# VectorE's 31-tap convolution reads its input from SBUF instead of PSUM, with rounding copies on ScalarE, the first LayerNorm by halves, and split head loads

### Which function is being tuned?

```python
D_MODEL, SEQ, CTX_LEN, GRID_W, CONV_WIDTH, CONV_K = 1024, 2048, 256, 64, 512, 31

def _conv_group(cv, cg, conv_w, conv_b, conv_ln_g, conv_ln_b):
    u = cv * jax.nn.sigmoid(cg)
    u = _dwconv1d(u, conv_w, conv_b, CONV_PAD, CONV_PAD)      # 31 taps along the tokens, by channel
    return jax.nn.silu(_layer_norm(u, conv_ln_g, conv_ln_b))

def _rglru(xc, wa, ba, wx, bx, lam, h0, reverse):
    r, i = sigmoid(_block_diag(xc, wa, ba)), sigmoid(_block_diag(xc, wx, bx))
    a = jnp.exp(-RG_C * r * jax.nn.softplus(-lam))
    return _linear_scan(a, sqrt(1 - a * a) * (i * xc), h0, reverse)

# the layer (the context gives only the start states of the scans)
h = x * (1 + sc1) + sh1                                       # sh1 ... g2 from silu(c) @ w_ada + b_ada
cv, cg, rx, rg = split(h @ w_in)
y_rg = (forward(rx) + backward(rx)) * gelu(rg)                # each: 4-tap conv, then _rglru
m = concat(_conv_group(cv, cg, ...), y_rg) @ w_out
x = layer_norm(ALPHA * x + g1 * m)
x = layer_norm(ALPHA * x + g2 * conv_ffn(x * (1 + sc2) + sh2))  # up, 3x3 depthwise conv, u * gelu(g), down
```

### What does the change do?

The taps of the convolution on VectorE (L1259) read `upad`, the copy in SBUF, in place of the PSUM bank; the first tap of each group still reads PSUM. ScalarE takes over the rounding copy of the slots 6 to 8 (`FIRST_ACT_HIGH`). The first LayerNorm handles the second of the three token tiles by halves, as it did the third, and the halo is masked by halves. The parameters are loaded in two pieces, the second one after the first three weight tiles, and the second weight tile is asked for before the last piece of `w_ada0`. ScalarE's order at the head and in the turns of the LayerNorm changes in a few places (not shown).

```diff
@@ -74,13 +74,14 @@
 U_TAP, U_TAPB, U_BA, U_BX, U_LAM, U_N = 0, 4, 5, 6, 7, 8
 COLS = {}
 _at = 0
-for _name, _n in (("b_ada", 6 * KT), ("unit", NPAR_SETS * GT * U_N), ("conv", GT * CONV_K), ("conv_b", GT),
+for _name, _n in (("b_ada", 6 * KT), ("row_sum", 2), ("real_l", EDGE), ("real_r", EDGE),
+                  ("unit", NPAR_SETS * GT * U_N), ("conv", GT * CONV_K), ("conv_b", GT),
                   ("cln_g", GT), ("cln_b", GT), ("ln1_g", KT), ("ln1_b", KT), ("start", 3 * NS),
-                  ("from_f", NS + 1), ("from_b", 2), ("real_l", EDGE), ("real_r", EDGE),
-                  ("real_s", (NB - 1) * SMASK), ("ident", P), ("row_sum", 2)):
+                  ("from_f", NS + 1), ("from_b", 2), ("real_s", (NB - 1) * SMASK), ("ident", P)):
     COLS[_name] = (_at, _n)
     _at += _n
 NPAR = _at
+EARLY_PAR = COLS["conv"][0]
 TAP_N = 10
 
 
...
@@ -475,15 +477,18 @@
                     ks = slice(h * KT // 2, (h + 1) * KT // 2)
                     s.dma_start(ada0[:, i, ks], w_ada0[i][:, ks]).then_inc(ada0_in[i][h], 16)
                 if i == 0:
-                    s.dma_start(pars[:], par).then_inc(par_in, 16)
+                    s.dma_start(pars[:, :EARLY_PAR], par[:, :EARLY_PAR]).then_inc(par_in, 16)
                 elif i in WIN_AT:
                     h = WIN_AT.index(i)
                     ks = slice(h * KT // 2, (h + 1) * KT // 2)
                     if h == 1:
                         weights(0)
                     s.dma_start(x_raw[WINDOW][:, ks], x_win[:, ks]).then_inc(win_in[h], 16)
-            weights(1)
+                    if h == 1:
+                        weights(1)
             weights(2)
+            s.wait_ge(c_in, 16)
+            s.dma_start(pars[:, EARLY_PAR:], par[:, EARLY_PAR:]).then_inc(c_in, 16)
             ada(0)
             ada(1)
             for i in range(N_LAND, AT[(W_OUT, 0)]):
@@ -767,20 +772,19 @@
                     if k % 4 == 3:
                         mm.then_inc(turned, 1)
 
-            for tt in OUT_TILES[:2]:
-                for k in range(GT, KT):
-                    if tt == OUT_TILES[0]:
-                        pe.wait_ge(rg_lo, 2 * (k - GT + 1))
-                        pe.wait_ge(*low_done(AT[(W_OUT2, k - GT)]))
-                    mm = out_part(k, tt)
-                mm.then_inc(out_mm, 1)
-            for h in range(2):
-                for k in range(GT, KT):
-                    mm = out_part(k, OUT_TILES[2], (h,))
-                mm.then_inc(out_mm, 1)
-                if h == 0:
-                    pe.wait_ge(g1_ready, 1)
-                    turn(0)
+            for k in range(GT, KT):
+                pe.wait_ge(rg_lo, 2 * (k - GT + 1))
+                pe.wait_ge(*low_done(AT[(W_OUT2, k - GT)]))
+                mm = out_part(k, OUT_TILES[0])
+            mm.then_inc(out_mm, 1)
+            for tt in OUT_TILES[1:]:
+                for h in range(2):
+                    for k in range(GT, KT):
+                        mm = out_part(k, tt, (h,))
+                        if tt == OUT_TILES[2] and h == 1 and k == GT:
+                            pe.wait_ge(g1_ready, 1)
+                            turn(0)
+                    mm.then_inc(out_mm, 1)
             for h in range(2):
                 row_part(3, h, OUT_BANK[2])
             turn(1)
...
@@ -1025,6 +1029,11 @@
                 if q < NB - 1:
                     first_tap(q, [3])
                 root(u)
+                if FIRST_ACT_HIGH <= q + 2 < NB:
+                    a.wait_ge(h_ready, q + 3)
+                    a.wait_ge(rx_mm, GT * (q + 1))
+                    a.wait_ge(h_hi, q + 1)
+                    a.activation(x_split[q + 2][:, 0], x_raw[q + 2], ACT.Copy).then_inc(h_hi, 1)
                 if q == SLOT0 + 2:
                     a.wait_ge(csub, 1)
                     a.activation(conv_sq, conv, ACT.Square).then_inc(csquare, 1)
...
@@ -1218,10 +1224,15 @@
                     v.tensor_tensor(x_split[WINDOW][:, 1, k], x[:, k], x_split[WINDOW][:, 0, k].bitcast(F32),
                                     ALU.subtract).then_inc(win_lo, 1)
 
+            v.wait_ge(c_in, 32)
+            link(prep, v.tensor_scalar(conv_w, conv_w, 0.5, None, ALU.mult))
+            assert count[prep] == PREP_END
+
             def x_parts(q):
-                v.wait_ge(h_ready, q + 1)
-                v.wait_ge(rx_mm, GT if q <= SLOT0 else GT * (q - 1))
-                v.tensor_copy(x_split[q][:, 0], x_raw[q]).then_inc(h_hi, 1)
+                if q < FIRST_ACT_HIGH:
+                    v.wait_ge(h_ready, q + 1)
+                    v.wait_ge(rx_mm, GT if q <= SLOT0 else GT * (q - 1))
+                    v.tensor_copy(x_split[q][:, 0], x_raw[q]).then_inc(h_hi, 1)
                 v.wait_ge(h_hi, q)
                 v.tensor_tensor(x_split[q][:, 1], x_raw[q], x_split[q][:, 0].bitcast(F32), ALU.subtract)\
                  .then_inc(h_lo, 1)
@@ -1256,7 +1267,7 @@
                         v.wait_ge(side_sum, (SIDE_N - 1) * (g + 1))
                         v.tensor_tensor(acc, acc, side[:, g, :], ALU.add).then_inc(conv_tap, 1)
                     else:
-                        v.scalar_tensor_tensor(out=acc, in0=u_ps(g, k, WIN), scalar=conv_w[:, g, k:k + 1],
+                        v.scalar_tensor_tensor(out=acc, in0=upad[:, g, k:k + WIN], scalar=conv_w[:, g, k:k + 1],
                                                in1=acc,
                                                op0=ALU.mult, op1=ALU.add).then_inc(conv_tap, 1)
 
@@ -1500,30 +1511,25 @@
             v.wait_ge(row_spread, 1)
             gate_row(g1_row, GATE_BANK, g1_ready)
 
-            def residual(o):
-
-                bank, t = OUT_BANK[OUT_TILES[o]], tmp[o % 2]
-                v.wait_ge(out_mm, o + 1)
-                v.tensor_tensor(t.rearrange("p (h f) -> p h f", f=HALF), ps[:, bank:bank + 2, :],
-                                g1_row.rearrange("p (h f) -> p h f", f=HALF), ALU.mult).then_inc(ln_product, 1)
-                v.wait_ge(ln_product, o + 1)
-                x = x_tile[:, OUT_TILES[o], :]
+            def residual(o, half=None):
+
+                cols = halves[half] if o else slice(0, D)
+                n = 2 * o + half if o else 1
+                x, t = x_tile[:, OUT_TILES[o], cols], tmp[o % 2][:, cols]
+                bank = OUT_BANK[OUT_TILES[o]]
+                v.wait_ge(out_mm, n)
+                if o:
+                    v.tensor_tensor(t, ps[:, bank + half, :], g1_row[:, cols], ALU.mult).then_inc(ln_product, 1)
+                else:
+                    v.tensor_tensor(t.rearrange("p (h f) -> p h f", f=HALF), ps[:, bank:bank + 2, :],
+                                    g1_row.rearrange("p (h f) -> p h f", f=HALF), ALU.mult).then_inc(ln_product, 1)
+                v.wait_ge(ln_product, n)
                 v.tensor_tensor(x, x, t, ALU.add).then_inc(ln_sum, 1)
-                v.wait_ge(ln_sum, o + 1)
-                for h in range(2):
-                    link(ln_step, v.bn_stats(stats[:, o % 2, h, :], x[:, halves[h]]))
-                v.bn_aggr(moments[:, o, :], stats[:, o % 2]).then_inc(ln_moments, 1)
-
-            def last_residual_half(h):
-
-                t, x = tmp[0][:, halves[h]], x_tile[:, OUT_TILES[2], halves[h]]
-                v.wait_ge(out_mm, 3 + h)
-                v.tensor_tensor(t, ps[:, OUT_BANK[OUT_TILES[2]] + h, :], g1_row[:, halves[h]], ALU.mult)\
-                 .then_inc(ln_product, 1)
-                v.wait_ge(ln_product, 3 + h)
-                v.tensor_tensor(x, x, t, ALU.add).then_inc(ln_sum, 1)
-                v.wait_ge(ln_sum, 3 + h)
-                link(ln_step, v.bn_stats(stats[:, 0, h, :], x))
+                v.wait_ge(ln_sum, n)
+                for h in range(2) if half is None else (half,):
+                    link(ln_step, v.bn_stats(stats[:, o % 2, h, :], x_tile[:, OUT_TILES[o], halves[h]]))
+                if half != 0:
+                    v.bn_aggr(moments[:, o, :], stats[:, o % 2]).then_inc(ln_moments, 1)
 
             def scales(o):
 
@@ -1561,12 +1567,12 @@
             v.wait_ge(tok_in, 16)
             v.wait_ge(g1_ready, 1)
             residual(0)
+            residual(1, 0)
             scales(0)
-            residual(1)
-            last_residual_half(0)
+            residual(1, 1)
+            residual(2, 0)
             scales(1)
-            last_residual_half(1)
-            v.bn_aggr(moments[:, 2, :], stats[:, 0]).then_inc(ln_moments, 1)
+            residual(2, 1)
             scales(2)
             for half in range(2):
                 v.wait_ge(ln_hat, 2 + half)
...
@@ -1734,16 +1741,18 @@
             for i in range(2):
                 low(first + i)
             halo = h2f[0]
-            g.wait_ge(h2_affine, KT)
-            for i, real in enumerate((real_l[:, PAD:], real_r[:, 0:HALO])):
-                t = halo[:, :, i * HALO:(i + 1) * HALO]
-                g.tensor_tensor(t, t, real.unsqueeze(1).broadcast_to([P, KT, HALO]), ALU.mult).then_inc(halo_step, 1)
+            for half in range(2):
```

(26 more changed lines are left out.)

### What does the profiler show before the change?

How to read it: one execution, slowest core, us unless ns; L and a number is a source line. 1 busy time by engine, 2 the same in 40 slices (tenths; PEclk the granted TensorE clock), 3 DMA queues, 4 the chain that set the end, 5 groups by cost and what they waited for, 6 DMA issues and landing times.

```text
span 601.8 us, 8546 instructions; the slowest of 8 cores (596.9 to 601.8 us)
## 1 busy us (share of the span) xinstructions
PE 549.2 (91%) x3118; PEld 488.2 (81%) x3118; DVE 482.0 (80%) x906; ACT 325.6 (54%) x527; POOL 316.7 (53%) x205
## 2 busy tenths in 40 slices
PE   5688999999898999888699699999999999999992
PEld 3258888978898899786477499999999999999981
DVE  1533699999998999999997778777677776776876
ACT  2133567239898978798723844444444444454441
POOL 0014689835763244115011796757657657666465
PEclk7568999989999999999699799999999999999997
DMA  8979995402323371352948045443543444444411
GB/s 251 326 249 286 293 296 181 167 1 85 134 66 142 107 268 48 106 176 70 266 158 291 0 142 175 153 149 126 161 148 122 158 141 139 141 140 139 134 79 70
DMA packets 23482, 94.53 MB, mean 157 GB/s; under 512 B 2704, under 2 KB 2832, under 8 KB 21136
## 3 DMA queue, kind: packets, MB, share of 16 engines
q1 hardware_dynamic: 22432, 90.31, 45.9%
q10 hardware_dynamic: 1008, 3.67, 2.1%
HBM read 92.92 MB, written 1.05 MB: 156 GB/s over the span
## 4 chain that ended last, share of the span: by engine, by line
PE 45%; DVE 35%; ACT 7%; DMA 6%; issue 4%; POOL 2%; SPq 1%; POOLq 0%; DVEq 0%; ACTq 0%
PE ps L567 30%; DVE work L1259 9%; PE ps L797 8%; DVE work L1272 5%; PE ps L742 5%; DMA work<-w_ada 4%; DVE work L1602 4%; DVE work L1315 3%; ACT work L905 2%; DVE work L1294 2%; DMA work<-w_mix 2%; DVE work L1301 2%; DVE work L1305 2%; DVE x L1226 1%; DVE x L1224 1%
## 5 line engine op out<-in xcount | busy, mean ns | idle before, releaser
L1677 POOL TENSOR_TENSOR ring<-work,ring 128x1024 fp32r<-128x1024 f32 x82 | 197.1, 2416 | 203.3 <-ACT ring L855 137.8
L567 PE MATMUL ps<-x,ring 128*128 128x384 f32 (+1 forms) x1344 | 247.1, 343 | 5.2 <-POOL ring L1677 3.4
L567 PEld LDWEIGHTS ps<-x,ring 128*128 128x128 f32 x1344 | 240.8, 191 | 12.4 <-issue 6.9
L1602 DVE SCALAR_TENSOR_TENSOR work<-ps,work 128x252 f32<-128x252 f32 (+1 forms) x352 | 167.1, 480 | 55.8 <-ACT work L1118 45.5
L567 PE MATMUL ps<-x,keep 128*128 128x260 f32 (+2 forms) x864 | 113.3, 290 | 5.8 <-DVE work L1272 5.0
L567 PEld LDWEIGHTS ps<-x,keep 128*128 128x128 f32 x864 | 110.1, 188 | 7.9 <-issue 6.9
L855 ACT ACTIVATE ring<-work 128x1024 fp32r<-128x1024 f32 x82 | 86.3, 1054 | 33.6 <-DMA work<-w_mix 17.5
L1698 POOL TENSOR_SCALAR work<-work,mod 128x260 f32<-128x260 f32 x64 | 54.0, 857 | 50.1 <-DMA work<-x_slot 50.1
L1118 ACT ACTIVATE work<-ps,work 128x256 f32<-128x256 f32 x44 | 25.0, 567 | 74.8 <-PE ps L567 74.8
L1259 DVE SCALAR_TENSOR_TENSOR work<-ps,pars,work 128x384 f32<-128x384 f32 x100 | 55.2, 608 | 0.8
L692 PE MATMUL ps<-work 128*128 128x256 f32 (+2 forms) x176 | 45.9, 414 | 7.4 <-DVE work L1272 7.4
(11 more groups left out here) (181 smaller groups left out, 542.6 us busy)
## 6 DMA issues: line engine op xcount, KB each, us to landing
work<-w_up SPq DMA_DIRECT2D x44, 512.0 KB, 3.9
work<-w_ada SPq DMA_DIRECT2D x32, 512.0 KB, 10.2
work<-w_mix SPq DMA_DIRECT2D x24, 512.0 KB, 8.1
work<-w_down SPq DMA_DIRECT2D x22, 512.0 KB, 3.3
work<-x_slot SPq DMA_DIRECT2D x8, 1040.0 KB, 6.5
work<-w_ada SPq DMA_DIRECT2D x8, 1024.0 KB, 18.6
work<-gate ACTq DMA_DIRECT2D x7, 512.0 KB, 4.4
work<-rows SPq DMA_DIRECT2D x2, 1024.0 KB, 6.8
```

What stands on the lines that cost most here:

```text
L567: mm = pe.matmul(dst, w[:, a, k * P:(k + 1) * P], x[:, b, k, lo:lo + n], start=k == 0 and i == 0, stop=k == KT - 1 and i == 2)
L1602: v.scalar_tensor_tensor(out=part, in0=z_of(p, s)[:, dr:dr + OWN // GRID_W, at:at + w], scalar=tap_w[:, p, s, k:k + 1], in1=part, op0=ALU. ...
L1677: g.tensor_tensor(hi[:, 1], land[LAND_OF[i]], hi[:, 0].bitcast(F32), ALU.subtract)\
```

### What were the times without the change?

| | |
|---|---|
| time, median of 3 runs | 603.76 us (603.41 to 604.46) |
| the profiled execution | 603.6 us, span of its slowest core 601.8 us, of the others 596.9 to 601.8 |
| TensorE, VectorE, ScalarE, GpSimd busy | 549.2, 482.0, 325.6, 316.7 us |
| the chain that ended last | TensorE 45%, VectorE 35%, ScalarE 7%, DMA 6%, issue 4%, GpSimd 2% |
| share of that chain in the convolution's taps (L1259) | 9% |
| the taps on VectorE | 100 instructions from 65.2 to 141.8 us, 601 to 623 ns each |
| VectorE's four adds of `side` (L1257) | 1343 ns in the mean |
| VectorE's rounding copies of the slots (L1224) | 8, 1296 ns in the mean |
| GpSimd's modulation of one block (L1698), at 115.4 us | 8 instructions in 4.6 us |
| wait for w_mix on the chain before the first tap | 10.4 us, to 63.1 us |
| first LayerNorm, from its first residual to the first FFN product | 318.7 to 342.5 us |

### What did the forecast say?

The prediction took VectorE to set the pace from 65 to 142 us, with lost time not made up later. Its terms, 38 + 4 - 5.5 - 3.9 - 2 = 31 us slower, gave 634 us, range 618 to 650.

### Did it help?

Run time went up by 4.5%.

The change makes the kernel slower: 631.55 us in the median of 9 runs beside 604.21 us for the kernel before (10 runs), a ratio of 1.0451 with a 95% interval of 1.0436 to 1.0465, or 27.3 us. The profiled execution took 630.8 us, with a span of 629.0 us on its slowest core and of 624.7 to 629.0 us on all. The prediction was 634 us (618 to 650). One of the 9 runs, with cores 4 to 7 at granted clocks of 0.79 to 0.82, took 676 us and is left out of the ratio; four of the experiments ran on a chip that slowed every execution, the kernel before to 640.89 us (median of 7), and their times are read against that.

The account below looks back on a forecast made before the run.

Parts of the forecast that it names:

- VectorE sets the pace, and what it loses isn't made up: Convolution, 65 to 142 us: 100 steps almost without a gap; from 154 us on VectorE is busy 167.5 of 176 us.
- GpSimd gets in between any two steps: Convolution steps with both operands in SBUF: VectorE stands still for all of each GpSimd run; 38 us added.
- the strongest case for the other side: Convolution: back-to-back VectorE steps keep GpSimd out, only gains of 5.5, 3.9 and 2 us stay, about 593 us; faster: 0.05.
- 38 + 4 us for GpSimd's work: Convolution: 38 us added by GpSimd's busy time, an estimated 4 us more where the 16 last steps meet the modulations.
- 5.5 us gained because a step from SBUF is shorter: Convolution's 100 steps: 553 ns each from SBUF instead of 608 ns from PSUM, saving 5.5 us of VectorE work.
- 3.9 us from three copies on ScalarE: Three rounding copies of 1.3 us each go from VectorE to ScalarE, a gain of 3.9 us.
- 2 us from the norm by halves and the head loads: Before the convolution: both together gain an estimated 2 us, its start hanging on weights of the same total bytes.
- the sum of +31 us: Whole kernel: 38 + 4 - 5.5 - 3.9 - 2 = 31 us slower, for 634 us.

### Why was the prediction right, and which of its terms were off?

**The main cause.** The changed kernel is 27.3 us slower because VectorE's 100 convolution steps, once both operands lie in SBUF, stand still while GpSimd runs its subtractions and adds. The stage of the steps (from the start of the first to the start of the last) grew from 76.1 to 107.6 us. With GpSimd's instructions cut to 8 columns and the steps still reading SBUF it took 75.3 us, with GpSimd's short adds whole 85.1 us. With the steps reading PSUM and the same cut to 8 columns it took 73.5 us, so the read from SBUF is not slow in itself. With the read put back to PSUM and all else of the change kept, the kernel took 601.6 us beside 604.8, instead of 631.6 beside 604.2.

The Trainium skill has a rule for this on its page "SBUF — State Buffer", section "Who interferes with whom": a VectorE instruction with two SBUF inputs contends with a GpSimd instruction that reads SBUF, and one with at most one SBUF input, outside the 2-port perf modes, doesn't. The traces agree with it: the steps that read PSUM take 601 to 623 ns under the same GpSimd work, those that read SBUF up to 2765 ns.

**VectorE sets the pace, and what it loses isn't made up: right.** The stage grew by 31.5 us. The kernel lost 27.3 us although the other changes gain 3.7 us (measured with the read put back), so the read cost it 31.0 us. VectorE was busy for 170.6 of the 180 us behind it.

**GpSimd gets in between any two steps: right for nearly all, not for any two.** The prediction took this from one pair of instructions behind the stage, where each side waited for the other. In the stage a step of 0.63 us took 2.66 us beside a subtraction, and 1.25 us beside an add. What it named as the strongest case for the other side, that steps back to back keep GpSimd out, does occur, but once on each core: one subtraction of 2.4 us took 6.2 us, as seven VectorE instructions went through ahead of it, and with GpSimd's instructions cut to 8 columns one of them took 7.0 to 10.6 us. In the changed kernel this saved nothing, since the subtraction then held the next step like the others did (2.76 us instead of 0.60). What lets GpSimd in at one place and not at another was not tried, so it was in part luck that the rule held for nearly all.

**38 + 4 us for GpSimd's work: too much.** The whole stage grew by 31.5 us. The 38 us were taken as GpSimd's full busy time, and not all of it holds VectorE: a subtraction of 2.4 us pushes it back by 2.03 us and an add of 1.0 to 1.2 us by 0.62 us. So 16 adds made 9.8 us and 11 subtractions 22.5 us. The modulations (GpSimd's scaling of the tokens of the context and the slots) were priced at 4 us; with the rest of GpSimd's work cut, SBUF and PSUM reads lay 1.8 us apart in the stage, modulations included. It was GpSimd that paid there: eight modulations took 9.6 us instead of 4.6.

**5.5 us gained because a step from SBUF is shorter: wrong.** The prediction set the step from PSUM (a multiply with an add, 608 ns) against an addition of two SBUF operands (553 ns), that is, two different instructions. The undisturbed step takes 601 ns from either memory, and with GpSimd's work cut the SBUF steps were the slower ones, with 621 against 609 ns in the mean. The Trainium skill's page "VectorE: DVE Perf Modes", section "The TRN2 errata — SBUF-src ops pay a fixed extra latency per instruction", has 58 cycles of fixed cost from SBUF and 120 from PSUM. At the page's 0.96 GHz that would be an estimated 65 ns less per step and 6.5 us in all; these runs show none of it for an instruction that reads one operand from PSUM and one from SBUF, and the measurement decides.

**3.9 us from three copies on ScalarE: fits.** From the last step to the first residual of the LayerNorm 3.6 us went away (176.9 to 173.3 us), and 3.7 us with the read put back (173.2 us). The copies were not tried alone. **2 us from the norm by halves and the head loads: too much.** The first step starts at 63.6 us before and at 63.7 us after, so the new order of the loads gained nothing there, and the stretch from the LayerNorm's first residual to ScalarE's first tap of the FFN took 29.7 instead of 30.0 us.

The two oversized terms, some 10 us too much loss and 7 us too much gain, cancel for the most part. That is luck: the sum of +31 us came nearer to the measured 27.3 us than its parts did.

### What carries over to other kernels?

Before an operand of a long run of VectorE instructions is moved from PSUM to SBUF, look at what GpSimd does at that time: with one of two operands in PSUM the two engines ran side by side here, and with both in SBUF each GpSimd subtraction of 1024 columns took 2.0 us from VectorE, each add of 384 columns 0.6 us, and each modulation of 260 columns an estimated 0.15 us (steps of 0.61 and 0.75 us by turns). Price such a collision by a pair of rows of the same kernel in which both engines wait, per instruction, not by an engine's busy time. Price an instruction by rows of the same operation: a plain addition with both operands in SBUF took 553 ns, the multiply with an add 601 ns at the shortest, with its multiplied operand in SBUF as in PSUM.

### What did the runs show of the hardware that was not expected?

- One multiply-add step of 384 columns takes 601 ns at the shortest with its first operand in PSUM or in SBUF; no saving.
- A waiting VectorE step ends 0.43 us after the GpSimd instruction that held it, although alone it takes 0.63 us, so the two together take less than the sum of their durations. Which part of the step is over by then wasn't tried.
- VectorE's steps can keep GpSimd out. Beside steps from SBUF an addition of 8 columns, 0.20 us beside steps from PSUM, took 8.75 us while 15 steps of 0.61 us went through, and a subtraction of 2.4 us took 6.19 us.
- GpSimd's modulations, 0.57 us each before (eight in 4.6 us), took 1.2 us each beside steps from SBUF, which took 0.61 and 0.75 us by turns.
- TensorE had next to nothing to do for 12.7 us (from 140.6 to 153.3 us), since it waited for VectorE's taps of the recurrence (L1283), which come behind most of the long convolution's in VectorE's order. From 142 to 154 us its granted clock was 0.50, which is the lower of its two levels, 1.2 of 2.4 GHz. This cost nothing that can be seen behind the stage: the recurrence took 173.3 us with it and 173.2 us in the run with the taps from PSUM, which has no such gap.
